# Two-layer block on one core: the first mixer's recurrent projections interleaved with queries and keys

## What was changed

The list now starts with `xr` 0, `q` 0 and then rounds of (`xr`, root and scan `rs` of the pair two before, `ssq`/`ssk`, the gates of the pair before, `q` or `k`). ScalarE takes over the decay product and two exponentials; `ri`, `decay`, `e_w`, `poly`, `sq`, `inv` have two buffers (the second in the ring's sixth slot). Attention jobs have fixed banks: `s0` 0/2, `s1` 1/3, `dT` 4, `o` and `osum` share 5/6, the slots' projections 7. On VectorE and ScalarE a slot's scores now come ahead of its `osum`, and the difference `diff` last. Units 2 to 11 of the modulation move behind the slots. x arrives and is squared in four pieces; ScalarE issues a small root before it waits for the sum; TensorE waits for h and for the merged rows chunk by chunk. The arithmetic is otherwise the same.

```diff
-def plan_first():
...
-    projections = ([("xr", i) for i in range(CR // 2)] + [("yr", 0)] + [("q", i) for i in range(4)]
-                   + [("k", i) for i in range(4)] + [("v", i) for i in range(4)])
...
+def plan_first(engine="PE"):
+
+    s = [("ss1",), ("xr", 0), ("lam",), ("q", 0)]
+    second = [("q", 1), ("q", 2), ("q", 3), ("k", 0), ("k", 1), ("k", 2)]
+    for i in range(1, 7):
+        s.append(("xr", i) if i < CR // 2 else ("yr", 0) if i == CR // 2 else ("v", 0))
+        if i >= 2:
+            s.append(("rs", i - 2))
+        s.append(("ssq", i - 1) if i <= 4 else ("ssk", i - 5))
+        if i <= CR // 2:
+            s += [("rg", 2 * i - 2), ("rg", 2 * i - 1)]
+        s.append(second[i - 1])
+    s += [("v", 1), ("ssk", 2), ("k", 3), ("ada", 0), ("v", 2), ("ssk", 3), ("ada", 1), ("v", 3)]
     slots = [("yr", i) for i in range(1, 5)] + [("gate", i) for i in range(KD)]
     for n, p in enumerate(slots):
         s.append(p)
+        closing, opening = [], []
         if 3 <= n < HA + 3:
-            s.append(("osum", n - 3))
+            closing.append(("osum", n - 3))
         if 2 <= n < HA + 2:
-            s.append(("o", n - 2))
+            closing.append(("o", n - 2))
         if 1 <= n < HA + 1:
-            s.append(("dT", n - 1))
+            opening.append(("dT", n - 1))
         if n < HA:
-            s += [("s0", n), ("s1", n)]
-    s += [("brr", i) for i in range(4)] + [("bra", i) for i in range(4)] + [("wo", i) for i in range(4)]
+            opening += [("s0", n), ("s1", n)]
+        if engine == "PE":
+            s += closing + opening
+        else:
+            s += opening + closing
+        if n < HA:
+            s.append(("diff", n))
+    s += [("ada", 2), ("ada", 3)]
+    for i in range(4):
+        s += [("brr", i), ("ada", 4 + i)]
+    for i in range(4):
+        s += [("bra", i)] + [("ada", 8 + i // 2)] * (i % 2)
+    for i in range(4):
+        s += [("wo", i)] + [("ada", 10 + i // 2)] * (i % 2 == 0)
+    return s + last_of_first()
...
+    fixed = {"s0": (0, 2), "s1": (1, 3), "dT": (4,), "o": (5, 6), "osum": (5, 6), "brr": (0, 1, 2, 3),
+             "bra": (4, 5, 6, 7), "wo": (0, 1, 2, 3), "ss2": (4,)}
...
-    first = [w(6), w(7), w(8), ada(0), w(0), ada(1), w(1), ada(2), w(2), ada(3), w(3), ada(4), w(4), ada(5),
-             w(5), ada(6), w(9), ada(7), w(10), ada(8), w(11), ada(9), w(12), ada(10), w(13), ada(11), w(14)]
...
+    first = [w(6), w(0), w(7), w(1), w(8), w(2), w(4), w(3), ada(0), w(5), ada(1)] + [w(i) for i in range(9, 15)]
+    first += [ada(2), br(0), ada(3), br(1), ada(4), br(2), ada(5), br(3), ada(6), ("w_br_attn", 0, SLOT), ada(7),
+              ("w_br_attn", 1, SLOT), ada(8), ("w_out", 0, SLOT), ada(9), ada(10), ("w_out", 1, SLOT), ada(11)]
...
@@ sync
-            sp.dma_start(xT, a["xT"]).then_inc(s_x, 16)
+            for j in range(4):
+                sp.dma_start(xT[:, 2 * j:2 * j + 2, :], a["xT"][:, 2 * j:2 * j + 2, :]).then_inc(s_x[j], 16)
...
@@ tensor
-                    if kind == "xr" and i == 0:
-                        pe.wait_ge(s_h, KD)
...
+                    project(A, job, b, w, first % 4, hT, KD, 0,
+                            (lambda c: pe.wait_ge(s_h, c + 1)) if job == ("xr", 0) else None)
...
+                    project(A, job, b, w, 2 * (i % 2), src, KD, 0,
+                            (lambda c: pe.wait_ge(s_mrg, c // 2 + 1)) if job == ("wo", 0) else None)
...
@@ scalar
+            for j in range(4):
+                act.wait_ge(s_x[j], 16)
+                fn(x_sq[:, 2 * j:2 * j + 2, :], xT[:, 2 * j:2 * j + 2, :], ACT.Square).then_inc(s_sq, 1)
             act.wait_ge(s_const, 1)
...
+            fn(small[:, 6:7], eps[:, 0:1], ACT.Sqrt)
...
-                    if i % 2 == 1:
-                        act.sem_inc(s_ri, 1)
-                        act.wait_ge(s_dec, i // 2 + 1)
-                        fn(e_w, decay, ACT.Exp, scale=-0.5).then_inc(s_expw, 1)
-                        act.wait_ge(s_poly, i // 2 + 1)
-                        fn(poly, poly, ACT.Sqrt).then_inc(s_mult, 1)
...
+                    if j == 1:
+                        for c in range(2):
+                            own.mark(fn(decay[n % 2][:, c, :], ri[n % 2][:, 0, c, :], ACT.Copy,
+                                        scale=sp[:, 5, 2 * n + c:2 * n + c + 1]))
+                            own.mark(fn(e_w[n % 2][:, c, :], ri[n % 2][:, 0, c, :], ACT.Exp,
+                                        scale=sp[:, 4, 2 * n + c:2 * n + c + 1]))
+                        own.settle()
+                        if n >= 1:
+                            act.wait_ge(s_poly, n)
+                        fn(squared, e_w[n % 2], ACT.Square).then_inc(s_ri, 1)
+                elif kind == "rs":
+                    act.wait_ge(s_poly, i + 1)
+                    fn(poly[i % 2], poly[i % 2], ACT.Sqrt).then_inc(s_mult, 1)
...
@@ vector
-            ada_at = {("q", 0): 0, ("q", 2): 1, ("k", 0): 2, ("k", 2): 3, ("v", 0): 4, ("v", 2): 5,
-                      ("yr", 1): 6, ("yr", 3): 7, ("gate", 0): 8, ("gate", 2): 9, ("gate", 4): 10, ("gate", 6): 11}
...
+                elif kind == "rs":
+                    n = i
+                    dve.wait_ge(s_mult, n + 1)
+                    own(tt(decay[n % 2], poly[n % 2], ri[n % 2][:, 1], ALU.mult))
                     for j in range(2):
-                        own.mark(ts(decay[:, j, :], ri[:, 0, j, :], decay_rate[:, 2 * n + j:2 * n + j + 1], None,
-                                    ALU.mult))
+                        own.mark(dve.tensor_tensor_scan(rnnT[:, 2 * n + j, :], e_w[n % 2][:, j, :],
+                                                        decay[n % 2][:, j, :], 0.0, ALU.mult, ALU.add))
...
-                    own(tt(decay, e_w, e_w, ALU.mult))
...
+                elif kind == "diff":
+                    z = small[:, 12 + 8 * (i % 2):16 + 8 * (i % 2)]
                     dve.wait_ge(s_exp, i + 1)
                     own(dve.reciprocal(z, z))
```

More of the change, by code:

```diff
@@ L107, in plan_first @@
     return s
+VIRTUAL = ("rs", "lam", "ada", "diff")
 def banks_first(plan):
     narrow = ("pq", "key")
[L113 to L117, removed]
+    fixed = {"s0": (0, 2), "s1": (1, 3), "dT": (4,), "o": (5, 6), "osum": (5, 6), "brr": (0, 1, 2, 3),
+             "bra": (4, 5, 6, 7), "wo": (0, 1, 2, 3), "ss2": (4,)}
+    at, turns = {}, {"early": 0, "narrow": 0}
+    for job in plan:
+        kind, i = job[0], job[1] if len(job) > 1 else 0
+        if kind in VIRTUAL:
+            continue
+        if kind in fixed:
+            at[job] = fixed[kind][i % len(fixed[kind])]
+        elif kind == "h2r":
+            at[job] = 4 + i
+        elif kind == "gate" or (kind == "yr" and i > 0):
+            at[job] = 7
+        elif kind in narrow:
+            at[job] = turns["narrow"] % 4
+            turns["narrow"] += 1
+        else:
+            at[job] = turns["early"] % N_BANKS
+            turns["early"] += 1
+    return at
 def plan_second():
@@ L174, in plan_units @@
     ada = lambda i: ("w_ada", i, SLOT)
-    first = [w(6), w(7), w(8), ada(0), w(0), ada(1), w(1), ada(2), w(2), ada(3), w(3), ada(4), w(4), ada(5),
-             w(5), ada(6), w(9), ada(7), w(10), ada(8), w(11), ada(9), w(12), ada(10), w(13), ada(11), w(14)]
-    first += [("w_br_rnn", i, CR * 256) for i in range(4)] + [("w_br_attn", i, SLOT) for i in range(2)]
-    first += [("w_out", i, SLOT) for i in range(2)] + [("w_peer_q", 0, SLOT), ("sub_keys", 0, 2 * PH * PK)]
+    br = lambda i: ("w_br_rnn", i, CR * 256)
+    first = [w(6), w(0), w(7), w(1), w(8), w(2), w(4), w(3), ada(0), w(5), ada(1)] + [w(i) for i in range(9, 15)]
+    first += [ada(2), br(0), ada(3), br(1), ada(4), br(2), ada(5), br(3), ada(6), ("w_br_attn", 0, SLOT), ada(7),
+              ("w_br_attn", 1, SLOT), ada(8), ("w_out", 0, SLOT), ada(9), ada(10), ("w_out", 1, SLOT), ada(11)]
+    first += [("w_peer_q", 0, SLOT), ("sub_keys", 0, 2 * PH * PK)]
     first += [("w_peer_q", i, SLOT) for i in range(1, 4)]
@@ L208, in __init__ @@
         self.place = {}
-        for job, b in zip(plan, banks):
+        for job in plan:
+            if job not in banks:
+                continue
+            b = banks[job]
             self.place[job] = (b, self.base[b] + self.uses[b])
@@ L323, in build_program @@
         xc = [carve("A", 2, T) for _ in range(3)]
-        ri = carve("A", 2, 2, T)
-        decay, e_w, poly, gelu_y = (carve("A", 2, T) for _ in range(4))
+        extra = ring[:, 5 * SLOT:6 * SLOT].rearrange("p (n a b) -> p n a b", a=2, b=T)
+        ri = [carve("A", 2, 2, T), extra[:, 0:2]]
+        decay, e_w, poly = ([carve("A", 2, T), extra[:, n]] for n in (2, 3, 4))
+        squared = extra[:, 5]
+        gelu_y = carve("A", 2, T)
         blocks = carve("A", P)
@@ L328, in build_program @@
         dT = [carve("A", 3 * P) for _ in range(2)]
-        sq = carve("A", 2, T)
-        inv = carve("A", 2, T)
+        sq2 = [carve("A", 2, T), extra[:, 6]]
+        inv = [carve("A", 2, T), extra[:, 7]]
+        sq = sq2[0]
```

(149 more changed lines are left out.)

28 lines of the change are left out of this document (6 added, 22 removed).

## The computation

```python
def hybrid_block(x, ...):                       # first block
    h = rms_norm(x, norm1_g)
    q, k, v, xr, yr, gates = split(h @ w_in)    # 1024,1024,1024,1280,1280,2048 columns
    # attention branch: 8 heads, each with two score maps of 64 features
    q, k = rms_norm(q, q_norm_g), rms_norm(k, k_norm_g)          # per 64 features
    lam = exp(sum(lambda_q1*lambda_k1)) - exp(sum(lambda_q2*lambda_k2)) + lam_init
    probs = softmax(where(key_chunk <= q_chunk, q @ k.T * scale, NEG_INF))
    o = (probs[:, :, 0] - lam * probs[:, :, 1]) @ v
    attn = rms_norm(o, subln_g) * (1 - lam_init)                 # per head
    # recurrent branch: causal convolution of 4 taps, gates r and i, linear recurrence
    u = causal_depthwise_conv(xr, conv_w, conv_b)
    r, i = sigmoid(u @ w_a + b_a), sigmoid(u @ w_x + b_x)        # blocks of 64
    log_a = -8 * softplus(-rg_lambda) * r
    s_t = exp(log_a) * s_{t-1} + sqrt(1 - exp(2 * log_a)) * (i * u)
    rnn = s * gelu(yr)
    mixed = sigmoid(gate_a) * (attn @ w_br_attn) + sigmoid(gate_r) * (rnn @ w_br_rnn)
    x = x + mixed @ w_out
# second block: mod = silu(c) @ w_ada + b_ada gives its six modulation rows
```

## The kernel as it stood

| what | value |
|---|---|
| time, median of 3 runs | 2436.73 us (2435.7 to 2437.93) |
| the profiled execution | 2436.11 us, span 2434.4 us |
| TensorE busy | 2090.1 us (86%) |
| VectorE, ScalarE, GpSimd busy | 1006.9, 527.5, 501.9 us |
| stretch 60 to 75 us (the `xr` jobs) | TensorE 15.00 us busy with 71 matmuls, VectorE 13.28, clock 1.00 |
| stretch 90 to 105 us | TensorE 1.89 us busy with 3, VectorE 11.00, clock 0.53 |
| stretch 240 to 255 us (attention) | TensorE 11.01 us busy with 46, VectorE 9.40, ScalarE 7.26, clock 0.77 |
| stretch 345 to 360 us (branch projections) | TensorE 15.00 us busy with 71, VectorE 0.84, ScalarE 0.00, clock 1.00 |

### One profiled run, no edit

The page is one execution under the profiler, slowest core; times in us unless marked ns, Lnnn a source line. Parts: engine busy times, 40 slices in busy tenths (PEclk is TensorE's granted clock), DMA queues, the critical chain, the costliest instruction groups (busy, mean ns, idle before and its releaser), DMA issues.

```text
span 2434.4 us, 27139 instructions
## 1 busy us (share of the span) xinstructions
PE 2090.1 (86%) x8874; PEld 1185.8 (49%) x8875; DVE 1006.9 (41%) x2276; ACT 527.5 (22%) x941; POOL 501.9 (21%) x560
## 2 busy tenths in 40 slices
PE   7698799885868686867799959999999999999997
PEld 6566688752323332323578844444444444444443
DVE  5895521367676767675175241121111111111113
ACT  3414420112120211111115122222222222222221
POOL 0000000077777777776000000000000000000000
PEclk9899899997878888888999979999999999999998
DMA  7265353099999999999432418699999999999995
GB/s 294 104 260 224 126 194 131 35 377 409 405 410 409 410 409 408 403 402 415 177 139 104 173 44 375 257 429 428 429 428 429 428 429 428 429 429 428 429 428 225
DMA packets 111249, 784.27 MB, mean 322 GB/s; under 512 B 12992, under 2 KB 13248, under 8 KB 79584
## 3 DMA queue, kind: packets, MB, share of 16 engines
q1 hardware_dynamic: 37472, 515.18, 51.3%
q0 software_dynamic: 73728, 268.47, 27.8%
HBM read 782.55 MB, written 1.05 MB: 322 GB/s over the span
## 4 chain that ended last, share of the span: by engine, by line
PE 70%; issue 9%; DVE 6%; DMA 5%; POOL 5%; ACT 4%; POOLq 0%; DVEq 0%; ACTq 0%
PE ps L700 55%; PE ps L838 13%; DMA ring<-in_peer_u,arena 4%; POOL ring L662 4%; ACT arena L1215 2%; POOL ring L654 2%; PE ps L1038 1%; DMA ring<-in_peer_v,arena 1%; DVE arena L1527 1%; DVE arena L1600 0%; DVE ring L1410 0%; PE ps L1069 0%; DVE arena L1512 0%; ACT L1184 0%; DVE arena L1418 0%
## 5 line engine op out<-in xcount | busy, mean ns | idle before, releaser
L700 PE MATMUL ps<-ring,arena 128*64 128x512 f32 (+2 forms) x3328 | 742.8, 588 | 39.8 <-issue 39.4
L838 PE MATMUL ps<-ring,arena 128*128 128x512 f32 x1024 | 488.0, 640 | 173.1 <-ACT arena L1215 168.3
L700 PE MATMUL ps<-arena,ring 128*128 128x256 f32 x2272 | 520.3, 389 | 29.0 <-DVE arena L1418 13.1
L700 PEld LDWEIGHTS ps<-ring,arena 128*64 128x64 f32 (+1 forms) x3328 | 259.9, 139 | 498.3 <-issue 497.5
L700 PEld LDWEIGHTS ps<-arena,ring 128*128 128x128 f32 x2272 | 441.3, 195 | 104.1 <-issue 27.0
L838 PEld LDWEIGHTS ps<-ring,arena 128*128 128x128 f32 x1024 | 209.4, 207 | 450.3 <-issue 443.1
L1644 DVE CUSTOM_DVE_ANT_0 ring<-ring,ps 128x1024 f32<-128x1024 f32 x256 | 312.5, 1221 | 184.2 <-DMA ring<-in_peer_u,arena 172.8
L1886 DVE TENSOR_TENSOR arena<-ps,arena 128x512 f32<-128x512 f32 x66 | 45.7, 692 | 651.7 <-PE ps L1038 651.7
L700 PE MATMUL ps<-arena 128*128 128x128 f32 (+5 forms) x1494 | 231.7, 314 | 80.3 <-ACT arena L1139 21.1
L1342 ACT COPY arena<-ps 128x512 f32<-128x512 f32 (+1 forms) x198 | 108.4, 548 | 727.0 <-PE ps L700 670.8
L662 POOL DMA_INDIRECT ring<-in_peer_v,arena x256 | 245.4, 959 | 81.7 <-issue 73.5
(11 more groups left out here) (291 smaller groups left out, 1055.2 us busy)
## 6 DMA issues: line engine op xcount, KB each, us to landing
ring<-in_w_exp SPq DMA_DIRECT2D x192, 2048.0 KB, 17.1
ring<-in_w_in SPq DMA_DIRECT2D x24, 2048.0 KB, 8.1
ring<-in_w_ada SPq DMA_DIRECT2D x12, 2048.0 KB, 8.9
ring<-in_w_out SPq DMA_DIRECT2D x4, 2048.0 KB, 7.6
ring<-in_w_peer_q SPq DMA_DIRECT2D x4, 2048.0 KB, 7.7
ring<-in_w_br_rnn SPq DMA_DIRECT2D x4, 1280.0 KB, 5.4
ring<-in_w_br_attn SPq DMA_DIRECT2D x2, 2048.0 KB, 7.6
ring<-in_peer_u,arena POOLq DMA_INDIRECT x256, 6.7
```

The lines of the kernel that those rows point to most:

```text
L700: return pe.matmul(o, l, r, start=start, stop=stop)
L838: return pe.matmul(o, l, r, start=start, stop=False, skip_group_check=True)
```

## Expected

Before 484 us TensorE should set the time but other engines hold it up; minus 18 (projections), 4 (start), 20 (attention) and 1 to 2 (merge wait) sum to about minus 43, giving 2395 us, range 2381 to 2412.

## Measured

The kernel now needs 2.4% less time.

The changed kernel takes 2376.58 us (median of 8 runs, 2373.91 to 2381.09) against 2436.21 us before (8 runs): ratio 0.9756, 95% interval 0.9745 to 0.9766, so 59.6 us less.

The account below looks back on a forecast made before the run.

Parts of the forecast that it names:

- the two causes: Before 484 us, TensorE waits 21.1 us for VectorE's recurrent chains, and 24.2 us for attention banks the previous head's norm frees.
- The start: At the program's start, x in pieces and ScalarE's root table loaded early save 4 us of a 13.1 us wait.
- Recurrent projections interleaved with queries and keys: In the recurrent projections, interleaving keeps TensorE and VectorE busy; the 21.1 us wait and slow restart shrink: minus 18 us.
- mismatch: In interleaved rounds, about 5 us remain, with VectorE's round about 17.5 us and TensorE's about 16.
- Attention: In the attention, own banks remove 24.2 us of waits; heads 3 to 7 carry the new cycle fully: minus 20 us.
- the merge wait: TensorE's wait for merged rows, after the attention: 1 to 2 us gained.
- The forecast cycle: In the attention, a head takes about 12.8 us where it took 15.9, from maxima through transposes and scores.
- the whole cycle: In the attention, only heads 3 to 7 carry all of it; first heads and last four slots are TensorE-bound.
- Modulation moved behind the slots: Modulation moves under the branch projections, where VectorE idles and weights still come in time; no cost charged.
- The strongest rival: In interleaved rounds, in-order streams lock, 27 us for 16 over five rounds, giving about 2442 us; slower had chance 0.03.

## Looking back

### Why the prediction was right in direction and short by a third

It said 2395 us, a gain of about 42; the measured time is 2376.58 us and the gain 59.6, and the time lies below the range. The direction and the two causes were right. What failed are the sizes of two terms of its sum, the one for the recurrent projections and the one for the attention. The terms:

- **The start: 4 us forecast, 5.8 measured.** They come from squares of x in four pieces, ScalarE's root table loaded early (1.28 us off the path), and the first projection starting on the first piece of h instead of the eighth (0.50 us of multiplies ahead of it where there were 3.27). The prediction read 13.1 us of waiting at the start. Only 7.3 us of it were there; the other 5.8 us were the same kind of wait in front of the second norm's projections, after 429 us, and are still there.
- **Recurrent projections interleaved with queries and keys: 18 forecast, 29.2 measured, the main miss.** The wait of 21.1 us was read rightly. Two sizes were wrong, and one gain was not in the sum. The slow clock behind that wait was put at about 2 us (18 gained and 5 left, of 21.1 and the restart); it cost 5.5 us. And 5 us of "mismatch" between VectorE's round (17.5 us) and TensorE's (16 us) were charged. The rounds take 17.2 us on VectorE (masked copies at 69.09, 86.18 and 103.28 us) and 16.4 on TensorE, and TensorE never waited: each masked copy began 13 to 15 us after the gate matmuls of its pair, this lag grew by only 0.7 us a round for three rounds, and the value projections that follow need nothing of it. The gain outside the sum is 2.4 us in the first 96 matmuls, which ran partly at the low clock before (0.50 from 20 to 25 us) and not in the changed kernel. It is partly luck: the same matmuls at the same place of the list took 21.03 to 24.04 us over the changed kernel and its four undoings. With the old succession alone put back, and everything else of the change kept, the first scores came 24.8 us later and the kernel took 2398.45 us; 21.2 us of it are left once the difference in the start is taken off. So the 29.2 us are 21.2 for the interleaving, 2.4 for the clock at the start and 5.6 for the double buffers, the products moved to ScalarE and the later root together; these three were not taken apart, and interleaving without them was not run.
- **Attention: 20 forecast for it and the last slots together, 29.1 measured with the branch and output projections (of which 1.5 were forecast for the merge wait).** Between first and last scores 22.9 us were gained. Two sizes were wrong. The forecast cycle of 12.8 us a head measures 11.9: maxima 1.8, exponentials 1.7, table load and root 1.8, reciprocal and multiply 2.3, difference 1.9, transposes and scores 1.6, and 0.8 of gaps; the forecast had left 3.1 us for transposes, scores and gaps, beside a row in which the scores took 1.66 us at the low clock, and at full clock they take 0.93. And head 3, counted among those that carry the whole cycle, came 9.4 us after head 2 (16.2 before). With round-robin banks and the old order put back the distance was 94.8 us, 25.5 us of the 29.1 came back in the attention and the projections behind it, and the kernel took 2395.35 us; with the banks kept and only the order put back it took 2374.84 us. So the banks carry this gain and the order nothing measurable. Of the other 3.6 us, 1.8 are the difference of that distance from the 96.6 us before, with modulation in the slots, and 1.8 lie behind the last scores, where TensorE's wait of 2.0 us for the merged rows is gone.
- **Modulation moved behind the slots: named as free of cost, and it is,** with TensorE busy all through the branch projections (71 matmuls in each 15 us, at full clock). What the prediction did not say is that the move is needed: back in the slots it cost 10.8 us (2387.33 us). Before the change it was nearly hidden behind the wait for the bank: with that wait put back, the attention took 94.8 us without modulation in the slots, and 96.6 in the kernel before with it. With the wait gone VectorE is in each head's cycle and 4.9 us of modulation delay it.
- **Given back later: 0 forecast, 4.5 measured.** The rest of the program, untouched, took 2009.8 us in the changed kernel's profile and 2005.3 before. 2.8 us of it arise where TensorE restarts after the last expert rows of the first block, at a mean granted clock of 0.61 where it was 0.98: the four matmuls there take 3.80 us where they took 2.00. With parts of the change undone, the rest took 2004.8 to 2007.1 us, so this share moves with the kernel; its size was not tested by itself.

The strongest rival, ScalarE's 10 us and VectorE's 17 us in series in every round (2442 us), did not come about. They do run in series inside one pair: with the old succession put back a pair took 16.0 us, and VectorE stood idle for 6.3 us of it while ScalarE computed gates. In the new one VectorE has a query's norm to do in that time (reciprocal 3.35 us and multiply) and then waits 0.25 us.

The main cause of the outcome, then: TensorE was held up in two stretches, by 21.1 us of waiting for the recurrent chain and by 22.8 us of idling in the attention, and in both it also ran slowly (8.1 and 8.5 us more busy time for the same matmuls, 2.4 us of the first at the very start). Interleaving on top of the double buffers took away all of the first wait (with the old succession put back 15.8 us of it remain), own banks most of the idling in the attention.

### What to carry to other kernels

Price a wait of TensorE by its idle time plus what its neighbours cost at the lower clock: compare the busy time of the same number of matmuls right behind the wait and in a dense stretch, and keep a slow start of the program apart from it. An engine whose rounds are slightly longer than TensorE's need not cost anything: here VectorE's were 0.8 us longer for a few rounds, and work that did not need it followed. And where two jobs in a round-robin of banks tie a new head's scores to an old head's norm, give them banks of their own first; then look again at what was hidden behind that wait, since it will be in the path.

### What the runs showed of the hardware

The clock went down with long waits, but the length of a wait alone did not settle it. In the attention before, five waits of 3.9 to 4.3 us and one of 2.6 gave a mean granted clock of 0.86. Waits of up to 1.2 us, with TensorE idle 11% of the time in all, left it at 1.00 in the changed kernel; with the old succession of projections put back, the same jobs and the same lengths of wait gave 0.95, since one head ran at the low clock (its scores took 1.66 us and its projection 9.22). With the order alone undone, waits of up to 2.0 us gave 0.98. At the start, too, the first matmuls behind a wait of 3.2 us were granted 1.00 from 15 to 20 us in the changed kernel and 0.50 with the old succession put back. In the recurrent stretch before, the clock was down at 0.50 (1.2 of 2.4 GHz) from 95 to 105 us, while TensorE did nothing from 88 to 103 us, and full again in 110 to 115 us. The Trainium skill, "TensorE: Matmul & The Clock Gate", section "What's actually happening", says that "the default state is throttled, and activity releases the throttle"; these rows agree.

```profile
90.00:95.00 5.00, 0.00 (x0) 0.00 (x0) 2.27 (x6) 4.51 (x7) 0.00 (x0) 0.58 0.00 0
95.00:100.00 5.00, 0.00 (x0) 0.00 (x0) 4.76 (x8) 1.65 (x2) 0.00 (x0) 0.50 0.00 0
100.00:105.00 5.00, 1.89 (x3) 0.86 (x4) 3.96 (x8) 2.66 (x4) 0.00 (x0) 0.50 0.00 0
105.00:110.00 5.00, 5.00 (x18) 4.15 (x17) 4.84 (x10) 2.69 (x5) 0.00 (x0) 0.71 0.02 5
110.00:115.00 5.00, 3.52 (x17) 2.73 (x15) 4.65 (x8) 1.92 (x2) 0.00 (x0) 1.00 0.90 321
```

These are stretches of the kernel before. A change of ScalarE's function cost at most 1.6 us on the path here: a load of 1.28 us and 0.30 us of idle time before it. In the changed kernel's attention the root starts 0.02 us after the load ends:

```profile
205.91 1.28 ACT L1249 ACT_TABLE_LOAD   x1 [0.30 <-ACT arena L1233]
207.21 0.48 ACT L1249 ACTIVATE arena<-ps,arena 128x256 f32<-128x256 f32 x1
```

The Trainium skill, "ScalarE: Activation LUTs", section "What ACT_TABLE_LOAD costs", gives 1283 ns for the load, which this trace shows, and about 1380 ns of drain beside it, which it does not: only 0.30 us pass between the last exponential's read-out and the load. The loads for the exponentials and the gates start before their data are there (at 210.70 us for exponentials that begin at 215.79; at 208.33 us for a gate whose last matmul ended at about 209.0), so that of the three loads of a head only the root's is fully in the cycle.
